# Two transformer blocks on one core: the second block's modulation weights handled by GpSimd during the feed-forward stage

## The diff under test

GpSimd fetches the chunks of `ada_w_2[l]` with its own DMA queue into the three slots of `ring_tail`, from the mean of the norm ahead of the feed-forward part on, multiplies each by `cond`, folds it in three adds, and writes the result (128 x 256) to memory that is free there. TensorE's column products, without a bank of their own for each chunk, stand in three places: chunks 12 to 23 behind the feed-forward part (in its norm, some in place of idle products), chunks 0 to 11 ahead of the next layer's sixth input chunk, where VectorE works on the rope, or in the second block's first norm. ScalarE's scaling and VectorE's folding in the attention stage are gone. SyncE fills a slot of `ring_tail` in the next layer only when the folds are done. The table of semaphore counts for a layer is adapted (not shown).

```diff
@@ -259,8 +258,8 @@
         gate_full, up_full, conv_ready, silu_ready, act_ready = (
             [sem(f"{n}{i}") for i in range(2)] for n in ("gate_full", "up_full", "conv_ready", "silu_ready", "act_ready"))
-        ada_loaded = [sem(f"ada_loaded{s}") for s in range(SLOTS)]
-        mod_scaled, mod_ready = sem("mod_scaled"), sem("mod_ready")
+        ada_loaded = [sem(f"ada_loaded{s}") for s in range(SLOTS - 6)]
+        fold_step, folded, mods_full, mods_taken = sem("fold_step"), sem("folded"), sem("mods_full"), sem("mods_taken")
         ffn_loaded = [sem(f"ffn_loaded{s}") for s in range(6)]
@@ -285,9 +284,11 @@
         block = ctx.enter_context(nc.Block())
-        def ada_slot(c):
-            return (7 + 2 * c) % SLOTS
+        def fold(c):
+            if c < 12:
+                return flat[:, 3072 + c * CW:3072 + (c + 1) * CW]
+            return merged[:, c - 12, :] if c < 20 else kb[:, c - 20, :]
@@ -351,7 +352,7 @@
         def _(sp):
             f = Follow(sp, tensor_step, free)
-            turn = [0]
+            turn, folds = [0], [0]
@@ -362,6 +363,8 @@
                 sp.wait_ge(w_used[s], f.now(w_used[s]))
                 f.bump(w_used[s])
+                if s >= 6 and folds[0]:
+                    sp.wait_ge(folded, folds[0])
                 pieces = pieces if isinstance(pieces, list) else [pieces]
@@ -388,7 +391,6 @@
                         c = 6 + k if k < 12 else 18 + gate_rows(k) // 2
                         load(kpn(w_in[l])[:, :, c * CW:(c + 1) * CW])
-                        load(kpn(io["ada_w_2"][l])[:, :, k * CW:(k + 1) * CW], None, ada_loaded)
                     for n in range(4):
@@ -405,6 +407,7 @@
                         lambda i: kpn(ffn_in[l])[:, :, bass.ds(i * CW, CW)],
                         lambda i: kpn(ffn_out[l, bass.ds(i * CW, CW), :]), FF1 // CW, FFN1_TRIP)
+                    folds[0] += 24
             for l in range(DEPTH):
@@ -449,6 +452,7 @@
                                bass.AP(src.tensor, src.offset, [[0, 64], [1, 8 * 7 * 127]])).then_inc(windows_out, 16)
             pool.wait_ge(windows_out, 16 * DEPTH)
+            f.bump(mean_ready)
             for l in range(DEPTH):
@@ -462,6 +466,29 @@
                             pool.dma_start(bias[64 * side:64 * side + 64, h], src).then_inc(bias_in, 16)
+                    def fetch(c):
+                        pool.dma_start(tiles(ring_tail[:, c % 3, :], KD), kpn(io["ada_w_2"][l])[:, :, c * CW:(c + 1) * CW]).then_inc(ada_loaded[c % 3], 16)
+                    pool.wait_ge(cond_ready, 1)
+                    pool.wait_ge(mean_ready, f.now(mean_ready) + 2)
+                    f.bump(mean_ready, 3)
+                    for c in range(3):
+                        fetch(c)
+                    for c in range(24):
+                        w = tiles(ring_tail[:, c % 3, :], KD)
+                        pool.wait_ge(ada_loaded[c % 3], f.next(ada_loaded[c % 3], 16))
+                        pool.tensor_tensor(w, w, cond[:, :].rearrange("p (k o) -> p k o", o=1).broadcast_to([P, KD, CW]), ALU.mult).then_inc(f.count(fold_step), 1)
+                        pool.wait_ge(fold_step, f.now(fold_step))
+                        pool.tensor_tensor(w[:, 0:4, :], w[:, 0:4, :], w[:, 4:8, :], ALU.add).then_inc(f.count(fold_step), 1)
+                        pool.wait_ge(fold_step, f.now(fold_step))
+                        pool.tensor_tensor(w[:, 0:2, :], w[:, 0:2, :], w[:, 2:4, :], ALU.add).then_inc(f.count(fold_step), 1)
+                        pool.wait_ge(fold_step, f.now(fold_step))
+                        pool.tensor_tensor(fold(c), w[:, 0, :], w[:, 1, :], ALU.add).then_inc(f.count(folded), 1)
+                        if c + 3 < 24:
+                            pool.wait_ge(folded, f.now(folded))
+                            fetch(c + 3)
             pool.wait_ge(x_ready, f.now(x_ready) + 1)
@@ -548,15 +575,14 @@
                 spent.append(s)
-            def modulation(b, c):
-                turn[0] += 1
-                w = tiles(ring(ada_slot(c)), KD)
-                pe.wait_ge(mod_ready, f.next(mod_ready))
-                open_bank(b)
-                for j in range(2):
-                    mm(bank[b][:, j:j + 1], w[:, 0, j * P:(j + 1) * P], one, True, True, bank_full[b] if j else None)
-                spent.append(ada_slot(c))
+            def modulation(at, chunks, full=None):
+                for c in chunks:
+                    for j in range(2):
+                        ins = nc.tensor.matmul(bank[at][:, 2 * (c % 12) + j:2 * (c % 12) + j + 1], fold(c)[:, j * P:(j + 1) * P], one,
+                                               start=True, stop=True)
+                if full is not None:
+                    ins.then_inc(mods_full, 1)
@@ -580,20 +606,23 @@
                     nc.tensor.matmul(bank[7][:, :], zeros[:, 0:P], zeros[:, :], start=True, stop=True)
-            def spread_rstd(idle=0):
-                idle_products(3 if idle else 0)
+            def spread_rstd(idle=0, rest=None):
+                if rest is None:
+                    idle_products(3 if idle else 0)
+                else:
+                    rest()
                 pe.wait_ge(inv_ready, f.next(inv_ready))
...
                 idle_products(idle)
-            def norm_var(at=(4, 6), idle=(5, 8)):
+            def norm_var(at=(4, 6), idle=(5, 8), rest=None):
                 idle_products(idle[0])
                 for q in range(4):
                     var_piece(q, at)
-                spread_rstd(idle[1])
+                spread_rstd(idle[1], rest)
@@ -669,12 +698,16 @@
                 mean_piece(q)
             norm_var()
-            pe.wait_ge(cond_ready, f.next(cond_ready))
             for l in range(DEPTH):
...
                     turn[0] = 0
+                    if l:
+                        pe.wait_ge(mods_taken, 2 * l - 1)
                     for c in range(6):
+                        if c == 5 and l:
+                            modulation(5, range(12), mods_full)
                         if c in (4, 5):
@@ -692,8 +725,6 @@
                             else:
                                 features(6 + k % 2, xT)
-                            if u:
-                                modulation(2 + k % 2, k)
@@ -710,8 +741,8 @@
                         if u:
                             fill(u)
-                        else:
-                            modulation(2, 0)
+                        if u == 1 and l:
+                            pe.wait_ge(mods_taken, 2 * l)
                         if 1 <= u <= 16:
@@ -816,17 +847,23 @@
                     f.bump(x_ready)
                     ffn(FF1 // CW, FFN1_TRIP)
+                    pe.wait_ge(folded, 24 * (l + 1))
+                    modulation(0, range(12, 17))
                     for q in range(4):
                         pe.wait_ge(summed, f.next(summed))
                         mean_piece(q, 3)
-                    norm_var()
+                    modulation(0, range(17, 21))
+                    norm_var(idle=(0, 8), rest=lambda: modulation(0, range(21, 24), mods_full))
...
             for l in range(DEPTH):
                 turn[0] = 0
-                norm_var((0, 2) if l else (4, 6), (0 if l else 5, 8))
+                if l == 0:
+                    modulation(5, range(12), mods_full)
+                    pe.wait_ge(mods_taken, 2 * DEPTH - 1)
+                norm_var((0, 2) if l else (4, 6), (0, 8))
@@ -850,6 +887,8 @@
                 pe.wait_ge(dta_ready, f.next(dta_ready))
+                if l == 0:
+                    pe.wait_ge(mods_taken, 2 * DEPTH)
                 open_bank(5)
@@ -1158,6 +1197,11 @@
                                                ALU.add, ALU.subtract).then_inc(f.count(x_lo_ready if k % 2 else vector_step), 1)
+            def mods_take(l, at, b):
+                dve.wait_ge(mods_full, 2 * l + (1 if at else 2))
+                v.tensor_copy(mods[:, l, at:at + 24], bank[b][:, 0:24]).then_inc(mods_taken, 1)
@@ -1242,6 +1286,8 @@
                                         v.tensor_scalar(qhalf[0][m][:, 2 * j:2 * j + 2, :], src, half[m], None, ALU.mult).then_inc(f.count(vector_step), 1)
+                    if l:
+                        mods_take(l - 1, 0, 5)
                     for u in range(18):
@@ -1250,17 +1296,6 @@
                         if 1 <= u <= 16:
                             normalise(u - 1, u - 1 < 8)
-                        for c in fills(u):
-                            w = tiles(ring(ada_slot(c)), KD)
-                            dve.wait_ge(mod_scaled, f.next(mod_scaled))
-                            v.tensor_tensor(w[:, 0:4, :], w[:, 0:4, :], w[:, 4:8, :], ALU.add).then_inc(f.count(vector_step), 1)
-                            dve.wait_ge(f.last, f.now(f.last))
-                            v.tensor_tensor(w[:, 0:2, :], w[:, 0:2, :], w[:, 2:4, :], ALU.add).then_inc(f.count(vector_step), 1)
-                            dve.wait_ge(f.last, f.now(f.last))
```

(31 more changed lines are left out.)

## What the kernel has to compute

```python
s = jax.nn.silu(c)                                   # 1 x 1024
for l in range(DEPTH):                               # DEPTH = 2
    mod = s @ ada_w[l] + ada_b[l]                    # 1024 x 6144 weights for each l
    sh1, sc1, g1, sh2, sc2, g2 = [m[:, None, :] for m in jnp.split(mod, 6, axis=-1)]
    h = rmsnorm(x, norm1_w[l]) * (1.0 + sc1) + sh1
    ...
```

## Baseline

| | |
|---|---|
| time, median of 3 runs (lowest to highest) | 3057.61 us (3053.53 to 3058.78) |
| the profiled execution: its own time, its span | 3057.82 us, 3056.0 us |
| busy: TensorE, VectorE, ScalarE, GpSimd | 97%, 55%, 46%, 14% |
| chain that ended last: share of TensorE | 94% |
| chunks of `ada_w_2`: loads of 1 MB | 30 into `ring_head`, 18 into `ring_tail`, median 5.3 us to landing |
| granted TensorE clock, mean | 0.979 |

### One profiled run, no edit

One profiled execution on the slowest core, in us unless ns is written; L12 is line 12 of the kernel. 1 busy time (PEld: TensorE's weight loads), 2 busy tenths in 40 slices (PEclk: granted clock), 3 DMA queues, 4 the chain that ended last, 5 costly groups with the idle time before them and its releaser, 6 DMA issues.

```text
span 3056.0 us, 39019 instructions
## 1 busy us (share of the span) xinstructions
PE 2977.3 (97%) x16790; PEld 2681.8 (88%) x16805; DVE 1673.9 (55%) x1839; ACT 1395.0 (46%) x1609; POOL 418.5 (14%) x164
## 2 busy tenths in 40 slices
PE   8999999999999999999999999999999999999997
PEld 6888888998788888998889998888988889988886
DVE  2465223663555222664534444267778778787784
ACT  2564012342464112443223342167767676676773
POOL 1000000001000000000000000023433343343332
PEclk9999999999999999999999999989999999999998
DMA  9675623546575633544235554269999999999993
GB/s 300 210 244 170 202 83 111 192 160 195 187 235 191 213 98 100 176 166 142 83 111 186 187 176 129 73 231 359 344 352 358 337 355 346 351 357 340 351 352 132
DMA packets 392050, 678.84 MB, mean 222 GB/s; under 512 B 17184, under 2 KB 286528, under 8 KB 391744
## 3 DMA queue, kind: packets, MB, share of 16 engines
q1 hardware_dynamic: 389344, 666.82, 63.1%
q0 software_dynamic: 2528, 9.46, 1.1%
HBM read 675.19 MB, written 4.69 MB: 222 GB/s over the span
## 4 chain that ended last, share of the span: by engine, by line
PE 94%; DVE 3%; ACT 1%; issue 1%; DMA 0%; SPq 0%; POOL 0%; DVEq 0%
PE bank L500 92%; PE bank L581 1%; PE bank L1046 1%; PE bank L604 0%; DVE ka L1293 0%; ACT w_hi L1700 0%; ACT x_hi L1718 0%; DVE work L1267 0%; DMA const<-in_const 0%; DVE xT L1377 0%; ACT gates L1708 0%; DVE w_lo L1196 0%; DVE ring_tail L1257 0%; DVE work L1152 0%; DVE ew_lo L1606 0%
## 5 line engine op out<-in xcount | busy, mean ns | idle before, releaser
L1606 DVE TENSOR_TENSOR ew_lo<-ring_head,ew_hi 128x1792 fp32r<-128x1792 f32 (+1 forms) x288 | 680.8, 2397 | 199.2 <-ACT ew_hi L1922 199.2
L1922 ACT CAST ew_hi<-ring_head 128x1792 fp32r<-128x1792 f32 (+2 forms) x384 | 647.8, 1696 | 274.0 <-PE bank L500 274.0
L482 POOL TENSOR_TENSOR ew_lo<-ring_head,ew_hi 128x1792 fp32r<-128x1792 f32 (+1 forms) x96 | 389.6, 4058 | 1195.7 <-ACT ew_hi L1922 1195.7
L1196 DVE TENSOR_TENSOR w_lo<-ring_head,w_hi 128x2048 fp32r<-128x2048 f32 x108 | 247.6, 2292 | 227.0 <-ACT w_hi L1700 227.0
L1700 ACT CAST w_hi<-ring_head 128x2048 fp32r<-128x2048 f32 x108 | 205.2, 1903 | 300.5 <-PE bank L500 255.8
L500 PE MATMUL bank<-x_hi,w_hi 128*128 128x256 f32 x1152 | 321.1, 284 | 0.5 <-ACT x_hi L1718 0.3
L500 PE MATMUL bank<-x_hi,w_lo 128*128 128x256 f32 x1152 | 318.6, 283 | 0.0
L500 PE MATMUL bank<-x_lo,w_hi 128*128 128x256 f32 x1152 | 318.5, 283 | 0.0
L500 PE MATMUL bank<-xT,ring_head 128*128 128x256 f32 x1408 | 312.2, 381 | 1.7 <-issue 1.7
L500 PEld LDWEIGHTS bank<-xT,ring_head 128*128 128x128 f32 x1408 | 267.5, 191 | 39.3 <-issue 3.3
L500 PE MATMUL bank<-ew_hi,xe_hi 128*128 128x448 f32 x1024 | 295.0, 369 | 4.4 <-DVE ew_lo L1606 4.4
(11 more groups left out here) (337 smaller groups left out, 4376.9 us busy)
## 6 DMA issues: line engine op xcount, KB each, us to landing
ring_head<-in_moe_w_gate SPq DMA_DIRECT2D x128, 896.0 KB, 6.6
ring_head<-in_moe_w_up SPq DMA_DIRECT2D x128, 896.0 KB, 6.9
ring_head<-in_moe_w_down SPq DMA_DIRECT2D x96, 1024.0 KB, 7.0
ring_head<-in_w_in SPq DMA_DIRECT2D x58, 1024.0 KB, 7.5
ring_head<-in_ffn_w_in SPq DMA_DIRECT2D x44, 1024.0 KB, 7.7
ring_head<-in_ada_w SPq DMA_DIRECT2D x30, 1024.0 KB, 5.3
ring_tail<-in_w_in SPq DMA_DIRECT2D x24, 1024.0 KB, 8.4
ring_head<-in_ffn_w_out SPq DMA_DIRECT2D x22, 1024.0 KB, 6.1
```

What stands on the lines that cost most here:

```text
L482: pool.tensor_tensor(ew_lo[:, h, 0:n], ring(c % 6)[:, 0:n], ew_hi[:, h, 0:n].bitcast(F32), ALU.subtract).then_inc(w_used[c % 6], 1)
L1196: v.tensor_tensor(w_lo[:, h, :], ring(s), w_hi[:, h, :].bitcast(F32), ALU.subtract).then_inc(w_used[s], 1)
L1606: v.tensor_tensor(ew_lo[:, h, 0:n], ring(c % 6)[:, 0:n], ew_hi[:, h, 0:n].bitcast(F32), ALU.subtract).then_inc(w_used[c % 6], 1)
L1922: a.copy(ew_hi[:, c % DEPTH_HI, 0:n], ring(c % 6)[:, 0:n]).then_inc(f.count(part_hi), 1)
```

## Forecast, written ahead of the run

TensorE (97% busy) was taken to bound the kernel: 3057.6 us plus 120 us standing still for GpSimd's folds, less 32 us gained, gives 3146 us. Range 3085 to 3225 us; slower 90%, faster 7%, within 0.2% 3%.

## On the chip

New time over old: 1.0547, so slower.

The changed kernel takes 3223.36 us (median of 4 runs, 3218.03 to 3231.43) against 3057.24 us before (median of 4 runs, one more than in the table above): a ratio of 1.0547, 95% interval 1.0523 to 1.0572, so 166 us slower. The profiled execution took 3218.03 us, with a span of 3216.2 us.

A forecast was written before the change was run, and what follows sets the result against it.

The forecast's parts named there:

- the sum: Whole kernel: 3057.6 us before, plus 120 us of TensorE standing still, less 32 us of gain, makes 3146 us.
- The gain: Attention stages: 39 us of TensorE's column products and waits removed, some 7 us back in gaps elsewhere; about 32 us.
- GpSimd's cost per chunk: Feed-forward stage: 9.4 us of arithmetic, 0.5 us added for short operations, 1.04 us fetch issue; 10.9 us, 262 for 24.
- surcharge: GpSimd's folding in the feed-forward stage: short operations next to a busy VectorE add something, taken as 0.5 us a chunk.
- Both other cases: GpSimd's folding: about 7.5 us a chunk plus issue, kernel about 3031 us (faster: 7%); or over 13 us, past 3200 us.
- the dear case: GpSimd's folding: every short operation costs extra like the 1024-element form; over 13 us a chunk, kernel past 3200 us.
- VectorE, slowed by its neighbour, has slack in the stage: Feed-forward stage: VectorE, though slowed by GpSimd working beside it, has time to spare; no loss was added for it.
- wait expected at the stage's end: End of each feed-forward stage: TensorE stands still for GpSimd's last fold, about 262 - 202 = 60 us a layer.

## Looking back

### Why the prediction came out as it did

The measured 3223.4 us lies 1.6 us inside the upper end of the range of 3085 to 3225 us, and the direction was forecast. That the range held is in part luck: the two feed-forward stages lost 197 us where the sum had 120 us, and more than half of that came by a way that the sum put at nothing. The likeliest value, 3146 us, was 77 us short.

**The main cause.** In the feed-forward stage GpSimd's multiplies and adds and VectorE's operations with two inputs in SBUF exclude each other for whole operations. VectorE's split of a weight chunk into its low half went from 2.29 to 4.30 us in layer 0's stage, TensorE waited 57.8 us for it there instead of 2.0 us, a step took 25.2 us instead of 17.3, and the two stages became 98 and 99 us longer. Two runs show that it is this pair. With GpSimd filling memory instead of reading it, busy for over nine tenths of the time, the split took 2.29 us again and the stage 232 us instead of 306. With VectorE's split replaced by a fill and all of GpSimd's work kept, GpSimd's 1024-element add fell from 4.03 to 2.49 us, the stage to 248 us and the kernel to 3116 us (one run). With only half of the chunks folded, so that GpSimd was done long before the stage's end, the loss was halved, 47 to 49 us a layer, not gone.

**The gain: near.** The prediction took 39 us for the column products and their waits in the two attention stages and expected about 7 us back, 32 in all. The stretches outside the feed-forward stages became 21.8 and 18.8 us shorter, and the second block 4.1 us longer, 36.5 us in all. Of the products in their new places, those of five chunks, 3.7 us a layer, stand between the last dense product and the norm's mean and are counted in the stage below; with them the gain is about 29 us.

**GpSimd's cost per chunk: near in sum, with wrong parts.** The prediction had 10.9 us for a chunk and 262 us for 24, from VectorE's and GpSimd's work in the expert stage. Measured were 12.0 us (288.4 us from the first multiply to the last fold) beside a splitting VectorE. The first chunk, folded before VectorE's first split, took 9.7 us, issue of the next fetch included: 3.6 us for the multiply and 2.5, 1.35 and 0.8 us for the adds, 8.2 us in all where the prediction had 9.4 us and a surcharge. The rest of the 12 us is waiting for VectorE, which the surcharge of 0.5 us took for a small matter. Both other cases that the prediction named are met in part: GpSimd undisturbed is cheaper than in the expert stage, but not down to 7.5 us and not undisturbed here; and the time did pass 3200 us as in the dear case, but at 12.0 us a chunk, not over 13, and with almost no wait for the folds.

**"VectorE, slowed by its neighbour, has slack in the stage": this step failed.** VectorE was busy 120 of 192 us in that stage before the change, so it has slack as a sum. But the low half is made just ahead of the products that read it, into two buffers, so it can't run far ahead. In one step of layer 0 three splits in a row took 1.3, 4.1 and 0.7 us more than their 2.29 us, the copy 2.2 us more and the low half of the activations 0.8 us more, and the buffers did not cover that. That turned a wait expected at the stage's end (60 us a layer) into waits along the whole stage, 14 of them for the split in layer 0; the wait for the folds was just 2.3 and 2.1 us in the two layers, since both programs, locked to each other, ended together.

**What makes up the 98 us.** In layer 0, 89.5 us lie in the steps. Between 500 and 780 us TensorE was idle for 66 us (280 less 213.9 us busy), against 2 us in the 192 us from 520 to 712 us before. Its products, about as many as before, took 214 us instead of 190, at a mean granted clock of 0.86 instead of 0.99 of the full 2.4 GHz: behind a wait of 5.45 us, for one, the products ran at 0.50, 1.2 GHz, for 3.3 us. The prediction had no term for that. The other 8.1 us stand behind the steps, since the wait for the last fold and five chunks' column products were placed ahead of the mean of the norm, which had overlapped with the last dense products.

**How much is pace.** With the split replaced by a fill, the folds ended 237 us after the norm's mean, and in the kernel before the dense products end at 205. So without the split's share the change would still lose, 59 us in the one run; the other 107 us (3223.4 less 3116.1) go with the split as it is, reading two tensors from SBUF. A small part of them may be the fill's own shorter time, 1.77 us against 2.29 us. The low halves of the activations still met GpSimd in that run, but its last fold, not they, ended the stage. The forecast of 3146 us priced only this cost, a wait for GpSimd's pace at the stage's end, and priced it higher than the run shows: 120 us for the two stages where it was 81.

The Trainium skill states the rule behind the main cause on its page "SBUF — State Buffer", section "Who interferes with whom": GpSimd shares one pair of SBUF ports with VectorE under an exclusive lock; a VectorE operation with two SBUF inputs contends with a GpSimd operation that reads SBUF and not with one that only writes, and a VectorE operation in a two-port mode, which a copy can enter, contends with GpSimd and blocks it, or is blocked, for the whole instruction. The runs agree: 4.30 us beside reads, 2.29 us beside fills, and the copy of eight elements 2.37 us beside reads and 1.53 us beside fills. That this copy ran in a two-port mode no run here shows.

The Trainium skill's page "GPSIMD Engine Reference", section "3.1 Elementwise — side-by-side cycle accounting", gives 4497 ns for a GpSimd add of 2048 elements. By the adds here, 2.47 us for 1024 elements in the first chunk (2.25 us expected from half of it, an estimate), the trace roughly agrees; the multiply of 2048 elements by a value repeated along each row took 3.62 us, less than that.

### What to carry to other kernels

Before giving GpSimd arithmetic in a stage, list VectorE's operations there that read two tensors from SBUF or copy from SBUF to SBUF, and add both engines' times for them to one sum, as for one engine: here 7.7 us of VectorE's (three splits, one low half of the activations, one copy) and 16 us for two chunks of GpSimd's make 23.7 us in a step that had 17.3 us, and it became 25.2 us long. The two stages together lost 197 us, for some 30 us of work and waits taken off TensorE. An idle GpSimd and a VectorE at 60% are no sign of room if TensorE reads VectorE's results as they are made; and an operation whose time is far above its size beside another engine, such as a copy of eight elements at 2.4 us, is one that stands waiting inside its busy time.

### What the runs showed of the hardware that was not expected

- The waiting hides in busy time: GpSimd's 1024-element add shows 2.4 us or 4.35 us, its 256-element add 0.73 us or 2.68 us, the longer value being the shorter one plus about 1.95 us in both, nearly one split of VectorE.
- Turns don't always go by arrival. A split that started at 613.39 us, during GpSimd's issue of a fetch (613.08 to 614.01 us), ended only 2.15 us after the multiply that GpSimd began at 614.03 us, so the later multiply went first. One step later the same order came again: a split that started at 638.57 us ended at 644.97 us, behind the multiply of 639.20 to 642.81 us. What decides the order was not tried.
- A multiply of 2048 elements with the second operand repeated took 3.62 us on GpSimd and two adds of 1024 and 512 elements 3.7 us together: the adds cost 2.4 ns an element, the multiply 1.8.
- Fetches of 1 MB issued every 3 to 5 us by GpSimd filled the DMA engines (351 GB/s), and TensorE waited up to 14.8 us for a low half whose dense load the chain names; spaced by 9 us they cost at most 5.2 us in a stage.
